# Peer queries computed with tokens on the partitions and turned on TensorE, w_q in 512-column pieces, second mixer 18 ticks earlier

### What is the reference?

```python
x = x + merged @ w_out[l]                    # end of the mixer
h2 = rms_norm(x, norm2_g[l])
x = x + peer_ffn(h2, peer_w_q[l], peer_sub_keys[l], peer_u[l], peer_v[l])

def block(xb):                               # xb: 128 tokens x 1024
    q = (xb @ w_q).reshape(128, 8, 2, 128)   # w_q: 1024 x 2048
    s = einsum('thpd,pnd->thpn', q, sub_keys)
    v_half, i_half = top_k(s, 16)
    ...                                      # 16 experts of 16*16 candidates
    act = gelu(einsum('td,thkd->thk', xb, u[expert]))
    return einsum('thk,thkd->td', g * act, v[expert])
```

### What does the change do?

The queries are computed with the activations stationary and 512 columns of `w_q` moving, two heads at a time, into PSUM as token x (head, half, key dimension). ScalarE copies this to `nq` (in the buffer of `merged`), TensorE turns it in four 128x128 pieces, and ScalarE copies it to `qT`. `w_q` is loaded in 8 pieces of 512 columns x 512 rows, still 1 MB each, and each slot is freed after its own four matmuls. In ticks, the four pairs start 8 and 16 ticks after `x` is done, and at 214 and 228; before, heads 4 to 7 stood at 242 to 257. The first two key scores stand 7 and 10 ticks later or so (-52 and -49 for -59 and -55), and the second mixer begins 28 ticks ahead of the PEER part, for 10. Two small loads of gains go to ScalarE's queue, and ScalarE computes one square root ahead of the last deviation.

```diff
--- before.py
+++ after.py
@@ -64,7 +64,8 @@
 
 
 AUX_STEP = ("J0", "J1", "forget", "J2", "Z", "J3", "J5", "J4", "cmp_raw", "cmp_hidden", "cmp_kv",
-            "cmp_scores", "cmp_pT", "cmp_out", "foxT", "dilT", "nsaT", "mT0", "mT1", "h2T0", "h2T1")
+            "cmp_scores", "cmp_pT", "cmp_out", "foxT", "dilT", "nsaT", "mT0", "mT1", "h2T0", "h2T1",
+            "q0", "q1", "q2", "q3")
 
 
 def aux_numbers():
@@ -81,7 +82,7 @@
 
 
 J_SMALL, J_GATE, J_OUT, J_Q = 0, 6, 22, 24
-JOBS = 32
+JOBS = 28
 BY_ACT = [j < J_GATE or j >= J_Q or (j < J_OUT and (j - J_GATE) % 4 < 2) for j in range(JOBS)]
 
 
@@ -152,8 +153,8 @@
     out["mT"] = t + 1
     out["out"] = spread(16, t + 5, 2, 1)
     out["x"] = out["out"][-1] + 1
-    q = spread(64, out["x"] + 8, 4, 1) + spread(64, 242, 4, 1)
-    out["q"] = [q[16 * h:16 * h + 16] for h in range(PH)]
+    out["q"] = [spread(8, t, 1, 1) for t in (out["x"] + 8, out["x"] + 16, 214, 228)]
+    out["turn"] = [q[7] + 2 for q in out["q"]]
     return out
 
 
@@ -164,11 +165,12 @@
 H0, C0 = E2 + 12, TK["cmp"]
 C1 = C0 + 7
 T_NORM2 = TK["x"] + 2
-FIRST = TK["q"][0][15] + 1 - TICKS
-SECOND = TK["q"][1][15] + 1 - TICKS
-EARLY = 10
-assert TK["out"][-1] < T_NORM2 and T_NORM2 + 5 < TK["q"][0][0] and TK["q"][0][15] < TICKS - 64 + KEYS_AT
-assert TK["q"][3][15] < 242 and TK["q"][7][15] < TICKS + TK["gain1"] - EARLY
+FIRST = TK["turn"][0] + 2 - TICKS
+SECOND = FIRST + 3
+EARLY = 28
+assert TK["turn"][3] + 1 < TICKS + TK["square"] - EARLY and TK["turn"][3] + 1 < TICKS + TK["gain1"]
+assert TK["out"][-1] < T_NORM2 and T_NORM2 + 5 < TK["q"][0][0] and TK["turn"][0] + 1 < TICKS - 64 + KEYS_AT
+assert TK["turn"][3] - EARLY > TICKS - 32 * 3 + KEYS_AT
 assert H0 + HP * (HEADS - 1) + 10 <= TK["mT"]
 
 
@@ -221,6 +223,7 @@
         probT = proj[:, 512:1024].rearrange("p (a k) -> p a k", a=2)
         gate = proj[:, C_LG:C_LG + D]
         merged = proj[:, C_DV:C_DV + D]
+        nq = merged.rearrange("p (a c) -> p a c", a=2)
         value = sb("value", [P, NB, 768])
         Tk = sb("Tk", [P, 11, SEQ])
         Tq = sb("Tq", [P, 9, P])
@@ -403,11 +406,14 @@
                 if first <= n < first + 4:
                     c = n - first
             USED_BEFORE[n] = n_used
-            n_used += c is not None and c % 4 < 3
+            n_used += (n - L_Q) % 2 == 0 if n >= L_Q else c is not None and c % 4 < 3
         USES = n_used
 
         def slot(n):
             return wring[:, n % WSLOTS, :]
+
+        def quad_of(s, n):
+            return slot(LOADS * s + n)[:, 0:2048].rearrange("p (k c) -> p k c", k=4)
 
         def pair_of(s, n, width=D):
             return slot(LOADS * s + n)[:, 0:2 * width].rearrange("p (k c) -> p k c", k=2)
@@ -435,8 +441,10 @@
                 eng.wait_ge(cmp_used, 2 * s + 2)
             elif n < L_GATE[1]:
                 eng.wait_ge(aux_full, AUX[s]["cmp_raw"] + 1)
+            elif (n - L_Q) % 2 == 0:
+                eng.wait_ge(w_used, USES * s + USED_BEFORE[n] + 1)
             else:
-                eng.wait_ge(pmm_full, JOBS * s + J_Q + 4 * ((n - L_Q) // 4) + 4)
+                eng.wait_ge(pmm_full, JOBS * s + J_Q + (n - L_Q) // 2 + 1)
 
         def pmm_free(eng, s, j):
             n = JOBS * s + j - 2
@@ -497,8 +505,6 @@
 
                 sp.dma_start(x[:, 0, :], xr[:, 0, :]).then_inc(x_landed[0], 16)
                 sp.dma_start(ident[:, :], c_ident).then_inc(s_ident, 16)
-                sp.dma_start(rawg[:, :], gains[0].rearrange("(k c) -> k c", c=P)).then_inc(n_landed, 16)
-                sp.dma_start(rawg2[:, :], norm2_g[0].rearrange("(k c) -> k c", c=P)).then_inc(n_landed, 16)
                 for s in range(STEPS):
                     l = s // NB
                     if s and s % NB == 0:
@@ -530,8 +536,10 @@
                     chunk(s, L_OUT, w_out, 0)
                     sp.wait_ge(aux_full, AUX[s]["nsaT"] + 1)
                     sp.dma_start(gain, norm2_g[l].partition_broadcast(P)).then_inc(g_landed, 16)
-                    for c in range(2):
-                        chunk(s, L_Q + 4 * c, peer_w_q, c * D)
+                    for q in range(8):
+                        load(s, L_Q + q, quad_of(s, L_Q + q),
+                             peer_w_q[l].rearrange("(k p) c -> p k c", p=P)[:, 4 * (q % 2):4 * (q % 2) + 4,
+                                                                           512 * (q // 2):512 * (q // 2) + 512])
                 sp.wait_ge(h_done, 2 * STEPS)
                 sp.dma_start(gain, gains[DEPTH].partition_broadcast(P)).then_inc(g_landed, 16)
                 for b in range(NB):
@@ -769,6 +777,10 @@
                         pe.wait_ge(o_done, HEADS * s + HEADS)
                         turn("nsaT", [o_nsa[:, 2 * g:2 * g + 2, :].rearrange("p h d -> p (h d)") for g in range(2)])
 
+                    def turned_queries(q):
+                        pe.wait_ge(pmm_act, act_jobs(JOBS * s + J_Q + q))
+                        turn(f"q{q}", [nq[:, q % 2, c * P:(c + 1) * P] for c in range(4)])
+
                     yield TK["gain1"]
                     if s == 0:
                         pe.wait_ge(s_ident, 16)
@@ -817,27 +829,30 @@
                     turn("h2T0", [x[:, b, k * P:(k + 1) * P] for k in range(4)])
                     yield T_NORM2 + 1
                     turn("h2T1", [x[:, b, k * P:(k + 1) * P] for k in range(4, 8)])
-                    for hd in range(PH):
-                        for a in range(PK):
-                            for k in range(KC):
-                                n = 8 * a + k
-                                yield TK["q"][hd][n]
-                                j = J_Q + hd
-                                if n == 0:
-                                    if hd == 0:
-                                        pe.wait_ge(aux_done, aux["h2T1"] + 1)
-                                    pmm_free(pe, s, j)
-                                w = pair_of(s, L_Q + 4 * (hd // 4) + k // 2)
-                                if hd % 4 == 0 and a == 0 and k % 2 == 0:
-                                    landed(pe, s, L_Q + hd + k // 2)
-                                c = (hd % 4) * 256 + a * P
-                                last = mmul(pmm[:, j % 2, a * P:(a + 1) * P], w[:, k % 2, c:c + P], hT[:, k, :],
-                                            start=(k == 0), stop=(k == KC - 1))
+                    for q in range(4):
+                        j = J_Q + q
+                        for k in range(KC):
+                            yield TK["q"][q][k]
+                            if q > 0 and TK["q"][q][k] == TK["turn"][q - 1]:
+                                turned_queries(q - 1)
+                            if k == 0:
+                                if q == 0:
+                                    pe.wait_ge(aux_done, aux["h2T1"] + 1)
+                                pmm_free(pe, s, j)
+                            if k % 4 == 0:
+                                landed(pe, s, L_Q + 2 * q + k // 4)
+                            last = mmul(pmm[:, j % 2, :], hT[:, k, :], quad_of(s, L_Q + 2 * q + k // 4)[:, k % 4, :],
+                                        start=(k == 0), stop=(k == KC - 1))
+                            if k == 3:
+                                last.then_inc(w_used, 1)
                         last.then_inc(pmm_full, 1)
+                        if q == 3 or TK["turn"][q] < TK["q"][q + 1][0]:
+                            yield TK["turn"][q]
+                            turned_queries(q)
 
                 def key_scores(g):
                     s, u = g // PH, g % PH
-                    pe.wait_ge(pmm_act, act_jobs(JOBS * s + J_Q + u))
+                    pe.wait_ge(aux_done, AUX[s][f"q{u // 2}"] + 1)
                     if g >= 1:
                         pe.wait_ge(es_used, g)
                     for a in range(PK):
@@ -876,6 +891,8 @@
             def _(act):
                 A = nc.scalar.activation
                 steps = [0]
+                act.dma_start(rawg[:, :], gains[0].rearrange("(k c) -> k c", c=P)).then_inc(n_landed, 16)
+                act.dma_start(rawg2[:, :], norm2_g[0].rearrange("(k c) -> k c", c=P)).then_inc(n_landed, 16)
 
                 def chain(ins):
                     steps[0] += 1
@@ -1104,11 +1121,17 @@
                     take_h("h2T1", 1, g2T)
                     act.wait_ge(pmm_dve, dve_jobs(JOBS * s + J_OUT + 1))
                     deviation(s, b, 0)
-                    for hd in range(PH):
-                        yield TK["q"][hd][15]
-                        j = J_Q + hd
-                        act.wait_ge(pmm_full, JOBS * s + j + 1)
-                        A(qT[:, hd, :, :], pmm[:, j % 2, 0:256].rearrange("p (a t) -> p a t", a=PK), ACT.Copy).then_inc(pmm_act, 1)
+                    for t, q, half in sorted([(TK["q"][q][7], q, 0) for q in range(4)]
+                                             + [(TK["turn"][q] + 1, q, 1) for q in range(4)]):
+                        yield t
+                        if half == 0:
```

(9 more changed lines are left out.)

### What did one profiled run look like?

One profiled execution on the slowest core, in us unless ns is written; L12 is line 12 of the kernel. 1 busy time (PEld: TensorE's weight loads), 2 busy tenths in 40 slices (PEclk: granted clock), 3 DMA queues, 4 the chain that ended last, 5 costly groups with the idle time before them and its releaser, 6 DMA issues.

```text
span 1939.7 us, 19736 instructions
## 1 busy us (share of the span) xinstructions
PE 1605.5 (83%) x5128; PEld 773.1 (40%) x5128; DVE 1356.5 (70%) x3708; ACT 395.0 (20%) x1214; POOL 1147.4 (59%) x1085
## 2 busy tenths in 40 slices
PE   8998599999786777899888578999988677777776
PEld 3544534454352533444335243444434352222222
DVE  1431477879777776787866767796887687777754
ACT  2421211322120121131212011132212112111111
POOL 2000277556567776565666777664666677777774
PEclk9999899999997889999998889999998898999998
DMA  9656699999999999999999999999999999999997
GB/s 364 239 198 229 270 414 411 408 412 411 407 399 382 391 411 403 403 409 411 411 405 381 407 373 411 410 405 402 393 411 411 396 349 407 400 409 409 409 409 285
DMA packets 211879, 740.24 MB, mean 382 GB/s; under 512 B 21816, under 2 KB 34724, under 8 KB 211768
## 3 DMA queue, kind: packets, MB, share of 16 engines
q0 software_dynamic: 147984, 537.42, 70.2%
q1 hardware_dynamic: 63784, 201.56, 27.0%
HBM read 737.86 MB, written 1.05 MB: 381 GB/s over the span
## 4 chain that ended last, share of the span: by engine, by line
PE 36%; DMA 31%; DVE 13%; issue 11%; POOL 7%; ACT 2%; POOLq 0%; SPq 0%; DVEq 0%; ACTq 0%
DMA rows<-in_peer_v_dram,gidx 27%; PE acc L856 14%; PE pmm L570 11%; POOL rows L1177 7%; PE pmm L834 5%; DVE rows L1568 4%; DMA rows<-in_peer_u_dram,gidx 2%; DVE x L1594 1%; DMA wring<-in_w_in_dram 1%; PE pmm L606 1%; PE psc L630 1%; DMA wring<-in_peer_w_q_dram 1%; PE ppo L654 1%; PE ppo L645 1%; PE paux L558 1%
## 5 line engine op out<-in xcount | busy, mean ns | idle before, releaser
L856 PE MATMUL acc<-rows,diag 128*128 128x512 f32 x1552 | 811.5, 651 | 265.6 <-DMA rows<-in_peer_v_dram,gidx 243.4
L1177 POOL DMA_INDIRECT rows<-in_peer_u_dram,gidx x512 | 549.2, 1073 | 392.7 <-issue 122.2
L1177 POOL DMA_INDIRECT rows<-in_peer_v_dram,gidx x512 | 572.4, 1118 | 191.9 <-issue 134.0
L856 PEld LDWEIGHTS acc<-rows,diag 128*128 128x128 f32 x1552 | 288.4, 202 | 692.6 <-DMA rows<-in_peer_v_dram,gidx 411.2
L1568 DVE CUSTOM_DVE_ANT_0 rows<-rows,hn 128x1024 f32<-128x1024 f32 x388 | 473.5, 1222 | 114.5 <-DMA rows<-in_peer_u_dram,gidx 107.1
L570 PE MATMUL pmm<-wring,hT 128*128 128x512 f32 x1024 | 498.3, 606 | 10.8 <-DMA wring<-in_w_in_dram 6.8
L570 PEld LDWEIGHTS pmm<-wring,hT 128*128 128x128 f32 x1024 | 188.4, 195 | 206.5 <-issue 186.3
L1568 DVE CUSTOM_DVE_ANT_0 rows<-rows,pmm 128x1024 f32<-128x1024 f32 x124 | 151.2, 1220 | 66.5 <-DMA rows<-in_peer_u_dram,gidx 64.6
L1130 ACT ACTIVATE diag<-ident,wv 128x128 f32<-128x128 f32 x388 | 144.4, 393 | 171.3 <-DVE wv L1587 152.2
L1594 DVE SCALAR_TENSOR_TENSOR x<-rows,wv,x 128x1024 f32<-128x1024 f32 x124 | 159.2, 1284 | 20.8 <-DMA rows<-in_peer_v_dram,gidx 20.5
L834 PEld LDWEIGHTS pmm<-hT,wring 128*128 128x128 f32 x1024 | 128.8, 202 | 37.1 <-issue 20.5
(11 more groups left out here) (253 smaller groups left out, 1204.6 us busy)
## 6 DMA issues: line engine op xcount, KB each, us to landing
wring<-in_w_in_dram SPq DMA_DIRECT2D x96, 1024.0 KB, 9.6
wring<-in_peer_w_q_dram SPq DMA_DIRECT2D x32, 1024.0 KB, 9.9
wring<-in_w_in_dram SPq DMA_DIRECT2D x16, 1040.0 KB, 9.7
wring<-in_w_out_dram SPq DMA_DIRECT2D x16, 1024.0 KB, 9.2
wring<-in_nsa_w_v_dram SPq DMA_DIRECT2D x8, 1024.0 KB, 31.1
rows<-in_peer_u_dram,gidx POOLq DMA_INDIRECT x512, 11.3
rows<-in_peer_v_dram,gidx POOLq DMA_INDIRECT x512, 11.6
w1k<-in_nsa_w_k_dram SPq DMA_DIRECT2D x2, 2048.0 KB, 22.6
```

The costliest lines, as they stand in the source:

```text
L856: last = mmul(acc[:, half, :], diag[:, m % NDIAG, :], rows[:, n % ROWS, 512 * half:512 * half + 512], start=first, stop=True, skip_group_c ...
L1177: nc.gpsimd.indirect_dma_start(out=rows[:, n % ROWS, :], out_offset=None, in_=table.rearrange("l e d -> (l e) d"), in_offset=bass.Indirect ...
```

### What were the times without the change?

| | before |
|---|---|
| median of 3 runs | 1939.41 us (1935.23 to 1941.46) |
| profiled execution | 1941.52 us, span 1939.7 us |
| mean granted TensorE clock | 0.943 of full speed |
| busy: TensorE, VectorE, GpSimd, ScalarE | 83%, 70%, 59%, 20% |
| moved over the span | 740.24 MB, mean 382 GB/s |
| of it gathered rows / weights and others | 537.42 MB / 201.56 MB |
| chain that ended last | PE 36%, DMA 31%, DVE 13%, issue 11%, POOL 7% |
| DMA rate, 40 slices of 48.5 us | slices 0 to 4: 364, 239, 198, 229, 270 GB/s; from the sixth on mostly 400 to 414, with dips to 382 and 391, 381 and 373, 396 and 349 |

### What did the forecast say?

The DMA engines, near 411 GB/s, were taken to bound the kernel from about 205 us. Sum: 1939.4 - 13 (first queries) - 4 (later query stages) - 2 (square root and gain loads) = 1920.4, say 1920 us, range 1907 to 1934.

### What happened to the run time?

Change in run time: +0.33%.

The kernel after the change takes 1945.55 us (median of 20 runs, 1941.46 to 1949.83), against 1939.51 us before (20 runs). The ratio is 1.0033 with a 95% interval of 1.0025 to 1.0041: about 6 us slower, where 1920 us had been forecast, with a range up to 1934.

The account below looks back on a forecast made before the run.

Parts of the forecast that it names:

- The step that failed: Around the first queries: 5.3 MB more moved by 245 us, counted as 13 us won at 411 GB/s.
- A second term: Later query stages: even release of slots wins back about 4 us of some 24 us of DMA time lost in all three.
- this wait: First stage: VectorE meets the deviation's wait before its first dot product, so only six gathers go out before about 230 us.
- The rival of the forecast: VectorE's wait holds first dot products past 245 us, extra turns and copies delay key scores: 1950 us; chance of slower 0.06.
- The ring of weight slots: First queries: w_q holds all five slots, stalling loads, about 28 us lost; early freeing ends queries near 218 us, not 236.
- TensorE's work for the queries: Per step hardly changed: 32.4 us before, 31.1 us after, plus 4.4 us of turns, mostly beside the transfers.
- The square root ahead: End of the kernel: computing the square root ahead takes 1.3 us off.
- The 0.7 us: Start of the kernel: moving the gain loads takes 0.7 us off.

### Why was the forecast wrong?

**The main cause.** The second mixer stands 18 ticks earlier (a tick is one place in the list that all engines walk), and this costs 13 us. With only that put back, the kernel takes 1932.32 us, ratio 0.9965 to the kernel before, against 1.0033 as changed. Everything else in the change is worth about 7 us of gain, and with the queries' ticks also as before, 12 us (1927.55 us, ratio 0.9936).

**The step that failed.** The forecast counted 5.3 MB more moved by 245 us as 13 us won, and set nothing against it in any later stage; the early mixer was taken for a part of the gain. Measured, the first stage moved 3.1 MB more, which is 7.5 us, and from 600 to 720 us 4.1 MB less, which is 10 us lost. A second term, 4 us to be won in the later query stages, did not show either.

**Part one of the cost: 5.4 us in the opening.** Each engine works through one list in order. Ahead of the first dot product VectorE now has the reciprocal of the second mixer's deviation, and the deviation comes on ScalarE only behind the last queries. The deviation is what the mixer divides its input by. After the change, on VectorE:

```profile
223.16 0.16 DVE L1472 RECIPROCAL stat<-stat 128x1 f32<-128x1 f32 x1 [13.76 <-ACT stat L904]
...
228.79 1.23 DVE L1593 CUSTOM_DVE_ANT_0 rows<-rows,hn 128x1024 f32<-128x1024 f32 x1
```

and on GpSimd, which may not gather on without that dot product:

```profile
215.96 0.94 POOL L1202 DMA_INDIRECT rows<-in_peer_u_dram,gidx  x1 [0.30 <-issue]
230.83 1.87 POOL L1202 DMA_INDIRECT rows<-in_peer_v_dram,gidx  x1 [13.94 <-DVE actv L1593]
```

With only the mixer put back to 10 ticks the first dot product starts ahead of the reciprocal:

```profile
214.63 1.23 DVE L1593 CUSTOM_DVE_ANT_0 rows<-rows,hn 128x1024 f32<-128x1024 f32 x1
...
222.86 0.16 DVE L1472 RECIPROCAL stat<-stat 128x1 f32<-128x1 f32 x1 [0.96 <-ACT stat L904]
```

The reciprocal then waits 0.96 us, and the first stage, 180 to 250 us, moves 319 GB/s in place of 294. The forecast saw this wait, its time (about 230 us) and the gathers that go out before it (six; seven went), but thought that weights would fill the engines meanwhile: 5.3 MB more than before by 245 us. The trace shows 3.1 MB by 250 us. With the mixer put back it is (319 - 250) GB/s x 70 us = 4.8 MB. So the term was mis-sized by 5 us, and the early mixer made most of that. ScalarE has a second wait of this kind: with VectorE's wait alone moved back the kernel won 3.9 us, and then VectorE stood 15.36 us for a tanh that ScalarE held behind the mixer's first copy.

**Part two: 7.8 us behind the opening.** With only the opening left early (the deviation, VectorE's wait for it, the turned activations and the first 1024 columns of `w_in`) the kernel took 1938.78 us, so the rest of the early mixer costs 7.8 us. The bytes that the early mixer pulls forward are not won but borrowed. The kernel as changed is ahead of the one before by 3.1 MB at 250 us, but not in gathers: by 720 us GpSimd had issued 282 of them, for 286 before, 288 with only the opening early and 291 with the whole mixer put back. A gather moves 0.52 MB, 1.28 us at 411 GB/s, so nine gathers are 11.5 us. Once its weights are in, only gathers are left, and alone they did not fill the DMA engines. From 600 to 720 us the rate was 365 GB/s with 107 us without a weight load, 377 with 77 us and 392 with 52 us; but with the wide `w_q` loads in the changed kernel it was 376 with 110 us, so the length of the stretch explains only a part. The forecast counted bytes moved by 245 us as time won, at 411 GB/s, as if the engines would stay busy to the end.

**Why gathers alone leave the DMA engines idle.** The limit is GpSimd, which issues one gather after another with a pause of 0.30 us. In the changed kernel, first from 640 to 700 us, then from 1700 to 1800 us, in the last step:

```profile
L1202 POOL DMA_INDIRECT rows<-in_peer_v_dram,gidx x21 | 26.1, 1244 | 6.4 <-issue 6.1 <-PE acc L871 0.3
...
L1202 POOL DMA_INDIRECT rows<-in_peer_v_dram,gidx x39 | 36.7, 941 | 11.9 <-issue 6.1 <-DVE actv L1593 3.7 <-PE acc L871 2.1
```

In the last step an issue takes 0.94 us, and with the pause 0.52 MB every 1.24 us would be 423 GB/s, more than the engines carry; from 1660 to 1900 us they ran at 408 GB/s. From 640 to 700 us the mean over both tensors is 1.20 us, which with the pause allows about 350 GB/s, and 341 were moved. While weights load beside them, they fill the difference. Most long issues begin while VectorE works on two operands in SBUF, above all in a dot product of the rows and `hn`: in the changed kernel 281 issues that met no other long VectorE instruction took 1.41 us on average, up to 1.99. In the last step the second factor is read from PSUM (`pmm`), and 108 such issues took 0.94 us, none over 0.97. The other kernels show the same two groups; no run moved `hn` alone. TensorE's clock does not explain the difference between the kernels: from 600 to 720 us it was granted at 0.82 as changed and at 0.89 with the mixer put back, but GpSimd waited for TensorE's sums 7.7 and 8.7 us there.

**The later query stages** were to give back 4 us, because slots are released evenly. This did not show. In two windows of the last query stage the rate was 350 and 329 GB/s before the change; after it:

```profile
1560.00:1580.00 20.00, 13.73 (x33) 5.54 (x31) 14.57 (x42) 3.06 (x9) 16.04 (x14) 0.91 0.95 336
1580.00:1600.00 20.00, 12.69 (x16) 4.05 (x16) 15.73 (x38) 2.79 (x8) 15.50 (x15) 0.63 0.89 316
```

From 1500 to 1660 us it was 386 GB/s before, 374 as changed and again 386 with the mixer put back. Free slots help only if there is something to load. Queries that end sooner leave the stretch behind them empty: with the mixer at 10 ticks, moving the last two pairs of heads from ticks 214 and 228 to 240 and 248 made the kernel 5.6 us faster (ratios 0.9965 and 0.9936). So the earlier ticks of the queries cost time. Even release at unchanged ticks was not tried alone.

**The rival of the forecast**, a kernel of 1950 us, was half right in kind: VectorE's early wait holds the first dot products, but that is the 5.4 us of the opening and not the larger part. Its time was near the 1945.55 measured by luck: it asked for a first dot product past 245 us, which did not happen (228.79 us), and for delayed key scores, which nothing here shows. A slower kernel had been given a chance of 6%.

**Loads of 512 columns.** The forecast gave them no price. In the kernel before, this layout alone cost 6.6 us (1948.18 us, ratio 1.0034), because the chain of waits then stood 21.31 us at the second group of `w_q` in place of 16.30. In the changed kernel, going back to wide loads won 2.3 us (1941.97 us, ratio 1.0021), hardly more than the uncertainty. In the trace of the changed kernel a packet of 2048 bytes took 88.4 ns and one of 4096 bytes 168.7 ns, so two small ones take 8 ns more than a large one, 4 us for all of `w_q` over 16 engines. The Trainium skill says in "Perfetto Trace Analysis", DMA Optimizations, that batching small DMAs into larger ones, as from 2 KB to 4 or 8 KB, can improve throughput dramatically. Here a load is 1 MB in both layouts and only its packets differ; their times agree in direction, with 5% between the two sizes.

**What held.** The ring of weight slots was the cause of the hole around the first queries, and freeing slots early filled it in part (0 to 227 GB/s from 190 to 200 us, and no wait for `w_q`). TensorE's work for the queries hardly changed (129.7 us to 120.6 us, plus the turns). The square root ahead takes the table load of 1.28 us out of the end of the chain, which after the change reads:

```profile
1939.19 1.16 ACT hn L903 x2
...
1940.37 0.30 ACT stat L904
...
1940.69 0.17 DVE stat L1524
...
1940.89 1.28 DVE hn L1525
```

The 0.7 us that moving two small loads of gains was to win at the start didn't show: the second half of `hT` for the queries was no earlier after the change than before.

**What stays open.** Three stretches (180 to 250, 400 to 600 and 600 to 720 us) account for 10 of the 13.2 us of the early mixer. In the last query stage, 1500 to 1660 us, the profiled execution as changed moved 374 GB/s and the one with the mixer put back 386, though both have the same list there; one execution of each doesn't tell whether that belongs to the kernel. The second stretch, 400 to 600 us, isn't explained either. After the change its rate sinks to 369 and 337 GB/s at 410 to 430 us, where GpSimd waits 6.83 us for a row that VectorE adds up. With the mixer or all but its opening put back the stretch ran at 406 GB/s for 401, but at 402 with the queries' ticks put back as well, so it doesn't follow the early mixer alone; which pieces meet there wasn't tried.

### What carries over to other kernels?

When two streams share one set of DMA engines, count for each stage which of them can fill the engines alone, and spread the stream that can be moved over the stages where the other falls short; bytes pulled forward are only won if something else takes their place later. Ask also what limits the stream that is left: here it was GpSimd's time for each gather. Before moving a stage earlier on engines that work in order, list what stands behind each of its first waits on every engine. Here one wait of 14 us on VectorE, and behind it one on ScalarE, stopped the gathers. A change of several parts is worth taking apart: here one constant turned a gain of 7 us into a loss of 6.

### What did the runs show of the hardware?

A load's layout costs most where it competes. The same 1 MB `w_q` load landed in a median of 9.9 us with packets of 4096 bytes and 14.2 us with packets of 2048 bytes in the kernel before, far more than the 5% in packet time, while the gathers' packets stayed at 4096 bytes and 165 ns. The difference would fit engines that take turns between queues by packets, so that the queue with small packets gets fewer bytes a turn; no run here tests that alone. The Trainium skill, "DMA: Bandwidth & Descriptors", Queues, rings and completion order, describes such turns between queue rows, packet by packet, where a packet is a group of typically 9 to 17 descriptors; the packets counted here are single pieces of a row.

A gather's issue on GpSimd took 0.94 us beside a dot product of VectorE with one factor in PSUM, and 1.41 us on average, up to 1.99, when it began during one with both factors in SBUF. That lowers what gathers alone can move from above 411 GB/s to about 350.
